# Dependent steps of VectorE and ScalarE become items of their own, in an eight-core decoder trunk

**Trace summary.** The page is one execution under the profiler, slowest core; times in us unless marked ns, Lnnn a source line. Parts: engine busy times, 40 slices in busy tenths (PEclk is TensorE's granted clock), DMA queues, the critical chain, the costliest instruction groups (busy, mean ns, idle before and its releaser), DMA issues.

```text
span 2599.9 us, 51201 instructions; the slowest of 8 cores (2570.8 to 2600.1 us)
## 1 busy us (share of the span) xinstructions
PE 2321.9 (89%) x14844; PEld 1233.3 (47%) x14844; DVE 1814.8 (70%) x3323; ACT 1602.7 (62%) x2913; POOL 807.2 (31%) x1010
## 2 busy tenths in 40 slices
PE   5757898999888999799999999999999999979976
PEld 2423443444334544345566555545554555445555
DVE  5986997687668777976697556666567666666562
ACT  3474665454866476437699567657586686566652
POOL 2363245222443244443222102120122011165540
PEclk8878999999999999699999999999999999989988
DMA  8766699999899999888647743444444534588987
GB/s 163 184 144 179 137 192 188 199 214 180 174 240 169 212 196 228 243 243 270 190 153 244 250 140 138 140 144 163 143 152 136 191 140 128 162 280 287 303 274 236
DMA packets 123421, 503.78 MB, mean 194 GB/s; under 512 B 13824, under 2 KB 14352, under 8 KB 113936
## 3 DMA queue, kind: packets, MB, share of 16 engines
q1 hardware_dynamic: 101808, 420.04, 50.4%
q0 software_dynamic: 21344, 80.48, 21.7%
HBM read 505.24 MB, written 111.35 MB: 237 GB/s over the span
## 4 chain that ended last, share of the span: by engine, by line
PE 53%; DVE 16%; DMA 13%; issue 9%; ACT 5%; POOL 3%; DVEq 1%; SPq 0%; ACTq 0%; POOLq 0%
PE bank L1199 53%; DMA wf_s<-wbf 6%; DVE xc L1970 4%; DVE h L1970 2%; DMA wm_s<-wbf 1%; DMA hbx_s<-hin 1%; DVE xc L1967 1%; ACT L1544 1%; DMA gh_s<-Sng 1%; DVE h L1962 1%; DMA hbx_s<-hsp 1%; DVE Sx L1970 1%; DMA wm_s<-wts 1%; DMA Sng<-st_gh 1%; DVEq L715 1%
## 5 line engine op out<-in xcount | busy, mean ns | idle before, releaser
L1199 PE MATMUL bank<-hbx_s,wm_s 128*128 128x512 bf16 (+1 forms) x3040 | 625.7, 355 | 38.3 <-DMA wm_s<-wts 24.7
L1199 PE MATMUL bank<-hbm_s,wf_s 128*128 128x512 bf16 (+1 forms) x2560 | 519.8, 357 | 41.7 <-DMA wf_s<-wbf 18.6
L1199 PE MATMUL bank<-hid_s,wf_s 128*128 128x512 bf16 (+1 forms) x2560 | 502.8, 352 | 17.9 <-DMA wf_s<-wbf 11.4
L1199 PEld LDWEIGHTS bank<-hbx_s,wm_s 128*128 128x128 bf16 x3040 | 280.0, 100 | 315.3 <-issue 62.0
L1544 ACT ACT_TABLE_LOAD x266 | 341.3, 1283 | 68.8 <-PE bank L1199 33.3
L1199 PEld LDWEIGHTS bank<-hbm_s,wf_s 128*128 128x128 bf16 x2560 | 235.7, 101 | 277.7 <-issue 65.7
L1199 PEld LDWEIGHTS bank<-hid_s,wf_s 128*128 128x128 bf16 x2560 | 232.3, 99 | 257.0 <-issue 35.6
L1199 PE MATMUL bank<-yT_s,wm_s 128*128 128x512 bf16 (+1 forms) x1280 | 253.5, 358 | 29.4 <-POOL yT_s L2383 23.8
L1546 ACT ACTIVATE rl<-bank 128x512 f32<-128x512 f32 (+1 forms) x320 | 165.8, 533 | 180.9 <-PE bank L1199 168.9
L1962 DVE TENSOR_TENSOR hid_s<-bank,rl 128x512 bf16<-128x512 f32 (+1 forms) x256 | 147.4, 591 | 143.0 <-ACT rl L1546 139.8
L1970 DVE SCALAR_TENSOR_TENSOR xc<-u,pcol_s,xc 128x512 f32<-128x512 f32 (+2 forms) x288 | 190.5, 661 | 31.6 <-DVE xc L1970 1.4
(11 more groups left out here) (270 smaller groups left out, 4025.7 us busy)
## 6 DMA issues: line engine op xcount, KB each, us to landing
wf_s<-wbf SPq DMA_DIRECT2D x288, 512.0 KB, 6.2
wm_s<-wbf SPq DMA_DIRECT2D x284, 512.0 KB, 6.2
wbf<-wts POOLq DMA_DIRECT2D x68, 512.0 KB, 16.2
wf_s<-wts POOLq DMA_DIRECT2D x32, 512.0 KB, 11.8
wbf<-wf_s SPq DMA_DIRECT2D x32, 512.0 KB, 11.5
wm_s<-wts POOLq DMA_DIRECT2D x26, 512.0 KB, 10.3
wbf<-wm_s SPq DMA_DIRECT2D x26, 512.0 KB, 9.2
h<-hin SPq DMA_DIRECT2D x4, 2048.0 KB, 12.3
```

What stands on the lines that cost most here:

```text
L1199: return e.matmul(out, lhsT=lhsT, rhs=rhs, start=start, stop=stop)
```

**Old kernel.**

| what | value |
|---|---|
| time, median of 3 runs | 2603.9 us (2600.14 to 2610.43) |
| the profiled execution | 2602.5 us, span 2599.9 us |
| spans of the 8 cores | 2570.8 to 2600.1 us |
| TensorE matmul busy | 2321.9 us (89%) |
| VectorE busy | 1814.8 us (70%), 3323 instructions |
| ScalarE busy | 1602.7 us (62%), 2913 instructions, of them 266 table loads, 341.3 us |
| GpSimd busy | 807.2 us (31%) |
| chain that ended last | TensorE 53%, VectorE 16%, DMA 13%, issue 9%, ScalarE 5%, GpSimd 3% |

**Reference program.**

```
def _trunk(h, segs, states, p):                        # DEPTH = 2, D_MODEL = 1024, D_FF = 4096
    for layer in range(DEPTH):
        if layer % 2 == 0:                             # Mamba-2 SSD heads and RG-LRU blocks
            mixed, new = _even_mixer(h, segs, ..., p, j)
        else:                                          # GLA heads and HGRN2 heads
            mixed, new = _odd_mixer(h, segs, ..., p, j, layer)
        h = _layer_norm(ALPHA * h + mixed, p['ln1_g'][layer], p['ln1_b'][layer])
        h = _layer_norm(ALPHA * h + _sq_relu_mlp(h, p['mlp_w1'][layer], p['mlp_w2'][layer]), ...)
    return h, ...

def _even_mixer(h, segs, st, p, j):
    u = h @ p['w_in_even'][j]
    z, xbc, dt_raw, rg_gate, rg_x = jnp.split(u, EVEN_SPLIT, axis=-1)
    xbc, ssd_conv_new = _causal_dwconv(xbc, ...)       # 4 taps
    xbc = jax.nn.silu(xbc)
    ...
    dt = softplus(dt_raw + bias); a = -exp(a_log)
    y, ssd_new = _run_segments(_ssd_chunked, segs, (xs, dt, dt * a, bm, cm), s0)
    y_ssd = _rms_norm((y + d * xs) * jax.nn.silu(z), ...)
    xr, rg_conv_new = _causal_dwconv(rg_x, ...)        # 4 taps
    r, i = sigmoid(xb @ rg_wa + ba), sigmoid(xb @ rg_wx + bx)
    log_a = -RG_C * r * softplus(-lambda)
    hs, rg_new = _rglru_scan(exp(log_a), sqrt(-expm1(2 * log_a)) * (i * xr), s_rg)
    y_rg = hs * jax.nn.gelu(rg_gate)
    return concatenate([y_ssd, y_rg]) @ p['w_out_even'][j], ...

def _sq_relu_mlp(h, w1, w2):
    return jnp.square(jax.nn.relu(h @ w1)) @ w2
```

**Patch.** Items that held several dependent instructions are cut at the dependences, so each step is an item and other work can be listed between two of them. The instructions of the computation, their shapes and their number stay. The lists of all four compute engines and of the DMA queue, and the table of PSUM banks, are new as a whole. Some waits of the `dt` chain name the step really needed instead of the last of the former item.

```
     if key == "dve_cv":
-        return "a0 a1 a2 a3 b0 b1 b2 conv" if last else "b0 b1 b2 conv"
+        return "a0 b0 | a1 b1 | a2 b2 | a3 conv" if last else "b0 | b1 | b2 | conv"
     if key == "dve_s2":
-        return "c0 c" if last else "c0 c1 c2 c3 c4 c5 c6 c"
+        return "c0 c" if last else "c0 c1 | c2 c3 | c4 c5 | c6 c"
     if key == "dve_dt":
-        return ("la b hi r1 mid lo1 lo2 lo neg tlp tl | dt te dx" if last else "la b hi r1 mid lo1 lo2 lo neg tl | dt te dx")
+        return "la | b | hi | r1 | mid lo1 | lo2 | lo | neg | " + ("tlp tl" if last else "tl") + " | dt | te | dx"
     if key == "dve_rg2":
-        one = "g{0} | w{0} i{0} j{0} k{0} s{0} f{0} c{0}" if last else "g{0} | w{0} s{0} c{0}"
+        one = "g{0} | w{0} i{0} j{0} k{0} | s{0} | f{0} c{0}" if last else "g{0} | w{0} | s{0} | c{0}"
     if key == "dve_c1":
-        return "scan | q | k | l0 l" if last else "scan l0 l sub | q | k"
+        return "scan | q | k | l0 l" if last else "scan | l0 l | sub | q | k"
     if key == "dve_c3":
-        return "s" if last else "s0 s1 s2 s"
+        return "s" if last else "s0 | s1 | s2 | s"
     if key == "dve_c5":
-        return "g0 g1 y0 y" if gla else "g0 y"
+        return "g0 | g1 | y0 | y" if gla else "g0 | y"
-    "act_dt": "x d | te"      "act_gn": "q0 | q1 | q2 | q | l x"      "act_c5": "l x"
+    "act_dt": "x | d | te"    "act_gn": "q0 | q1 | q2 | q | l | x"    "act_c5": "l | x"
-    "act_rg1": "e0 | e1 | r0 | i0 | r1 | i1 | a0 q0 | a1 q1 | l0 | l1 | w0 | w",
+    "act_rg1": "e0 | e1 | r0 | i0 | r1 | i1 | a0 | q0 | a1 | q1 | l0 | l1 | w0 | w",
-    FIXED.update({"act_ls" + _s: "q", "act_lnA" + _s: "m t | l e", "dve_lnA" + _s: "v",
+    FIXED.update({"act_ls" + _s: "q", "act_lnA" + _s: "m t | l | e", "dve_lnA" + _s: "v",
...
     (dve_program, the convolution)
+                        if m == 0:
+                            ts(o, src(3), pc("cw", 4 * c + 3), ALU.mult, pc("cb", c), ALU.add).then_inc(me, 1)
+                        else:
+                            w.wait_ge(*at("dve_cv", p, i, "%s%d" % (t, m - 1)))
+                            stt(o, src(3 - m), pc("cw", 4 * c + 3 - m), o, ALU.mult, ALU.add).then_inc(me, 1)
```

The head of ScalarE's list, before and after:

```
-cv.0 cv.1 cv.2 sl.0 sl.1 dt.0.d sl.2 cv.3 dt.0.te cv.4 sl.3 cv.5 z.0 s1.0.d1 cb.0 s2.0.eb sl.4 s2.0.b0 s1.0.d0 dt2.0.t bt.0 sl.5 s2.1.eb dt2.0.e z.1
+cv.0 cv.1 dt.0.x dt.0.d sl.0 cv.2 sl.1 cv.3 cv.4 sl.2 sl.3 dt.0.te s1.0.d1 cv.5 sl.4 s2.0.eb dt2.0.e cb.0 s2.0.b0 s2.1.eb s1.0.d0 dt2.0.t z.0 bt.0
```

More of the change, by code:

```diff
@@ L569 @@
+su.1 c1.1.b c1.1.e km.1 c1.2.e c1.2.b su.2 su.3 km.2 c1.3.b c1.3.e su.4 su.5 km.3 c0a.4 c1.4.e c1.4.b su.6 su.7 c0a.5 km.4 c1.5.e c1.5.b su.8 c0a.6
+km.5 c1.6.b c1.6.e su.9 c0a.7 km.6 su.10 c1.7.e km.7 c1.7.b su.11 c0a.8 c1.8.e c1.8.b km.8 su.12 c0a.9 c1.9.b c1.9.e c0a.10 km.9 su.13 lsf.1 c1.10.e
+c1.10.b km.10 c0a.11 c1.11.e c1.11.b su.14 lsf.3 lsf.5 lsf.7 km.11 su.15 lsm.1 lsm.3 lsm.5 lsm.7 lsf.1 lsf.3 lsf.5 lsf.7
 """,
     "sp": """
[L571 removed]
@@ L598 @@
+wf.20 wf.21 wf.22 wf.23 wf.24 wf.25 wf.26 wf.27 wf.28 wf.29 wf.30 wf.31 hs.0
 """,
@@ L1573, in act_program @@
                     x, te = V["dr"][0], V["dr"][3]
-                    if part == "d":
+                    if part == "x":
                         w.wait_ge(*at("pe_dt", p, 0, "d"))
@@ L1578, in act_program @@
                         act(x[0:80, :], ps(kind, p, i)[0:80, 0:n], AF.Exp, "le", bias=pc("dtb")[0:80]).then_inc(me, 1)
+                    elif part == "d":
                         w.wait_ge(*at("act_dt", p, 0, "x"))
@@ L1689, in act_program @@
                     act(V["eblS"][:, :], ps(kind, p, i, "e")[:, 0:16], AF.Exp, "et").then_inc(me, 1)
-                elif kind == "gn" and part != "x":
+                elif kind == "gn" and part[0] == "q":
                     k = ("q0", "q1", "q2", "q").index(part)
@@ L1695, in act_program @@
                     act(yT_of(p)[:, 4 * i + k, :], V["Y"][k][:, :], AF.Square).then_inc(me, 1)
-                elif kind == "gn":
+                elif kind == "gn" and part == "l":
                     w.wait_ge(*at("pe_gn", p, i, "s"))
@@ L1705, in act_program @@
                 elif kind == "rg1":
-                    j, t = 1 if part in ("e1", "r1", "i1", "q1", "l1", "w") else 0, i % 2
+                    j, t = 1 if part in ("e1", "r1", "i1", "a1", "q1", "l1", "w") else 0, i % 2
                     blk = 2 * i + j
@@ L1743, in act_program @@
                         act(I[:, :], ps(kind, p, i, "i%d" % j)[:, 0:n], AF.Tanh, "gt", scale=0.5, bias=dc("hbx", blk)).then_inc(me, 1)
-                    elif part[0] == "q":
+                    elif part[0] == "a":
                         w.wait_ge(*at("act_rg1", p, i, "r%d" % j))
                         act(A[:, :], A[:, :], AF.Exp, "le", scale=dc("sch", blk), bias=dc("sch", blk)).then_inc(me, 1)
+                    elif part[0] == "q":
                         w.wait_ge(*at("act_rg1", p, i, "a%d" % j))
@@ L1783, in act_program @@
                         act(r, b1[:, 0:n], AF.Square, scale=1.0 / D).then_inc(me, 1)
-                    else:
+                    elif part == "l":
                         w.wait_ge(*at("dve_lnA" + s, p, 0, "v"))
                         act(r, r, AF.Ln, "le", bias=LN_EPS).then_inc(me, 1)
+                    else:
                         w.wait_ge(*at("act_lnA" + s, p, 0, "l"))
@@ L1932, in act_program @@
                     dv = 256 if i < 4 else 128
-                    w.wait_ge(*at("pe_c5", p, i, "s"))
-                    q = back(p, i, 1)
-                    if q:
-                        w.wait_ge(*at("dve_c5", *q, "y"))
                     r = V["rs"][:, :]
-                    act(r, ps(kind, p, i)[:, 0:n], AF.Ln, "le", scale=1.0 / dv, bias=RMS_EPS).then_inc(me, 1)
-                    w.wait_ge(*at("act_c5", p, i, "l"))
-                    act(r, r, AF.Exp, "le", scale=-0.5).then_inc(me, 1)
+                    if part == "l":
+                        w.wait_ge(*at("pe_c5", p, i, "s"))
+                        q = back(p, i, 1)
+                        if q:
+                            w.wait_ge(*at("dve_c5", *q, "y"))
+                        act(r, ps(kind, p, i)[:, 0:n], AF.Ln, "le", scale=1.0 / dv, bias=RMS_EPS).then_inc(me, 1)
+                    else:
+                        w.wait_ge(*at("act_c5", p, i, "l"))
+                        act(r, r, AF.Exp, "le", scale=-0.5).then_inc(me, 1)
                 elif kind == "p1":
@@ new lines, in dve_program @@
+                    if part == "la":
+                        w.wait_ge(*at("act_dt", p, 0, "d"))
+                        if middle:
+                            w.wait_ge(*at("pe_s2", p - 1, 7, "u"))
+                            w.wait_ge(*at("dve_rg2", p - 1, 2, "c1"))
+                        ts(r[0:80, :], x[0:80, :], dc("a")[0:80], ALU.mult).then_inc(me, 1)
+                    elif part == "b":
+                        w.wait_ge(*at("dve_dt", p, 0, "la"))
+                        scan(bb[0:80, :], rst[0:80, :], r[0:80, :], 0.0).then_inc(me, 1)
+                    elif part == "hi":
+                        w.wait_ge(*at("dve_dt", p, 0, "b"))
+                        if middle:
+                            w.wait_ge(*at("pe_s1", p - 1, 7, "g0"))
+                            w.wait_ge(*at("pe_s1", p - 1, 7, "g1"))
+                            w.wait_ge(*at("pe_s2", p - 1, 7, "e"))
+                            w.wait_ge(*at("dve_rg2", p - 1, 2, "c0"))
+                        e.tensor_copy(out=bsp[0:80, :], in_=bb[0:80, :]).then_inc(me, 1)
+                    elif part == "r1":
+                        w.wait_ge(*at("dve_dt", p, 0, "hi"))
+                        tt(r[0:80, :], bb[0:80, :], bsp[0:80, :], ALU.subtract).then_inc(me, 1)
+                    elif part == "lo1":
+                        w.wait_ge(*at("dve_dt", p, 0, "r1"))
+                        e.tensor_copy(out=bsp[32:64, :], in_=r[32:64, :]).then_inc(me, 1)
+                        e.tensor_copy(out=nbsp[64:80, :], in_=r[64:80, :]).then_inc(me, 1)
+                    elif part == "lo2":
+                        w.wait_ge(*at("dve_dt", p, 0, "lo1"))
+                        tt(r[64:80, :], r[64:80, :], nbsp[64:80, :], ALU.subtract).then_inc(me, 1)
+                    elif part == "lo":
+                        w.wait_ge(*at("dve_dt", p, 0, "lo2"))
+                        e.tensor_copy(out=bsp[64:80, :], in_=r[64:80, :]).then_inc(me, 1)
+                    elif part == "neg":
+                        w.wait_ge(*at("dve_dt", p, 0, "mid"))
+                        w.wait_ge(*at("dve_dt", p, 0, "lo"))
+                        ts(nbsp[0:80, :], bsp[0:80, :], -1.0, ALU.mult).then_inc(me, 1)
+                    elif part == "tl":
+                        w.wait_ge(*at("dve_dt", p, 0, "b"))
+                        if middle:
+                            w.wait_ge(*at("pool_rg2", p - 1, 2, "y1"))
+                        if last:
```

(161 more changed lines are left out.)

876 lines of the change are left out of this document (440 added, 436 removed), and 34 rows, old and new, of tables (BANKS, FIXED).

**After the run.** The edit cost 1.7% of the run time.

| | before | after |
|---|---|---|
| time, median of 4 runs each | 2607.16 us | 2649.93 us |
| ratio after / before | | 1.017, 95% interval 1.0121 to 1.0218 |
| VectorE busy | 1814.8 us | 1779.2 us |
| TensorE busy | 2321.9 us | 2326.5 us |
| ScalarE's table loads | 266 | 272 |

A forecast was written before the change was run, and what follows sets the result against it. The prediction took TensorE to bound the kernel from 1200 us on, and VectorE's dependent chain to bound layer 0's mixer passes. It summed 2604 - 28 - 5 + 5 to about 2576 us, range 2540 to 2612.

The forecast's parts named there:

- + 5 for what the reshuffled lists lose elsewhere: Outside the counted gains, the newly ordered lists were allowed to cost 5 us.
- the 28 us of gain: Layer 0's four mixer passes: of 85 us VectorE time saved, a third was estimated on the path, 28 us.
- a third of VectorE's saving lies on the path: Layer 0's passes: DMA and the mixer's own latency bound part of them, so 28 of 85 us counts.
- The saving per dependent step: VectorE: about 0.2 us comes free per dependent step with other work between; 108 steps, 22 us per layer-0 pass.
- The three dependent taps: VectorE's convolution taps: three take 2.46 us, 0.82 us each, against independent instructions starting 0.60 us apart.
- the gain shows in layer 0's first passes: Layer 0's mixer passes run through VectorE's chain while TensorE is busy only 125.55 of the first 200 us.
- At most 5 us: Layer 1: VectorE's freed time is hidden under TensorE, so the gain there is at most 5 us.
- strongest way to the other side: More table switches and misjudged DMA landings stall TensorE, giving about 2625 us; slower by over 0.5% had chance 0.14.
- more table loads: ScalarE: items between Exp, Ln and Gelu steps force 40 more loads at 1.28 us, 51 us, half on the path.
- misjudged landings of DMA pieces: TensorE-bound passes: the new order misjudges when DMA pieces land, so TensorE stalls where it did not; no separate size.
- the 2625 us: Whole kernel's time if the slower outcome came true, with half of 51 us of ScalarE table loads on the path.

**Why the prediction was wrong.**

The prediction was 2576 us (2540 to 2612), faster with 0.66; it is 2649.93 us, 1.7% slower.

- The main cause of the slowdown is DMA traffic that no longer fits the lists. GpSimd issues 68 casts of layer 1's weights, DRAM to DRAM, beside layer 0, and their places in its list were new too. Without the casts (layer 1 then loads layer 0's stored weights, and its results are other numbers) the old kernel takes 0.9849 and the changed one 0.9878 of the old time. So the casts cost 39 us in one and 76 us in the other, 37 of the 43 us. With the new cast places alone, the old kernel took 1.5 to 2.2% more. With half of the third pass's casts moved out of it, that pass of the changed kernel fell from 355 to about 302 us.
- The step that failed is the term "+ 5 for what the reshuffled lists lose elsewhere", together with the 28 us of gain counted over layer 0's four passes of 512 tokens. No row stood behind the 5. Measured, these four passes changed by -15, 0, +57 and +12 us. In the third, TensorE idled 67 us instead of 33 and its granted clock fell from 0.97 to 0.92. In the trace before the change the DMA engines are busy for 0.94 to 0.95 of the third and fourth pass; in the prediction "DMA" only helps to say why a third of VectorE's saving lies on the path, and what a new order of DMA issues might cost there is no term.
- The saving per dependent step, some 0.2 us, was right, partly by luck. The three dependent taps take 2.46 us from the first start to the last end, so with 0.74 us for the last they start 0.86 us apart and not 0.82; and the rows set them against another kind of instruction, 0.60 us apart. A tap followed by independent work of its own kind is followed after 0.67 us, as here in the changed kernel, so 0.19 us is saved:

```profile
834.30 0.74 DVE L2039 SCALAR_TENSOR_TENSOR xc<-u,pcol_s,xc 128x512 f32<-128x512 f32 x1
834.97 0.74 DVE L2039 SCALAR_TENSOR_TENSOR h<-h,pcol_s,lnrstdf 128x512 f32<-128x512 f32 x1
```

- The Trainium skill, "VectorE: DVE Perf Modes", section "The DRAIN you can't avoid", says that the next operation waits for the pipe to empty, and that one which is not held starts earlier. For the second half the trace before agrees: independent instructions of 0.69 us start 0.60 us apart.
- That setting steps apart makes the kernel faster was right too. VectorE's idle time before the convolution taps fell from 31.6 to 6.9 us, and with the taps of each convolution put back to back the changed kernel took 1.0282 of the old time instead of 1.017, some 29 us more. VectorE itself then lost about 17 us (2.8 us busy, 14.5 us idle before the taps), half of 0.2 us for each of the 181 pairs; what makes up the rest stays open. Its fall in busy time from 1814.8 to 1779.2 us does not show this step, as it is 1782.0 us with the taps back to back.
- That the gain shows in layer 0's first passes was right for the first, 229 us against 244; the second was 247 us as before. "At most 5 us" in layer 1 was too low: its five passes (the sixth to the tenth) are 14 us shorter together, the sixth 195 us against 202 and the eighth 265 against 270.
- It is the fit of casts to lists, and no single place. With the casts put back behind their old compute items the changed kernel took 1.0176, no gain: its third pass still issued 33 of them, against 34 in the changed kernel and 29 in the old one. Half of the third pass's casts moved to the sixth pass, or to the sixth and seventh, cost those passes most of what the third gained (1.0145 and 1.013). The new order of SyncE's own list was not tried by itself, so how much of the misfit is its part is not shown.
- The prediction's strongest way to the other side named two things, more table loads and misjudged landings of DMA pieces. The second came true, though in layer 0's third pass and not where it was put, in the passes bound by TensorE, and it had no price of its own: the 2625 us were worked out from 40 table loads alone (half of 51 us on 2604 us is nearer 2630). Table loads rose by 6 (7.7 us of ScalarE): that part was wrong.
- The 8 us that remain between the two kernels without casts are within the intervals. Without casts the new lists win 23 us in the first two passes and lose 18 and 22 us in the third and fourth (the 18 are moved work, the 22 are for the most part idle time of TensorE), then recover some. In the fourth pass TensorE waits for VectorE and ScalarE, longest 5.5 us for a late step of the dt chain; listing the first nine steps of that chain together left the pass at 279 us. What else in the lists makes it wait stays open.

**What to carry to other kernels.**

When lists of several engines are made anew together, cost the DMA issues in them as carefully as the compute. Read the DMA share of each stage first: here the loss fell where it was 0.94 to 0.95 before the change, in passes where TensorE was busy for nine tenths of the time. Background transfers are part of the schedule; time both schedules once without them, as here, to see how much of a difference is theirs, and count how many fall into each stage, as their cost need not be proportional. And cut a large regeneration into parts that can be measured alone: here the setting apart of taps was a gain of about 1%, hidden under losses of nearly 3%.

**What the runs showed that was not expected.**

- The same 68 casts cost 39 us with one set of lists and 76 us with another. Loads of 512 KB took 13.7 us (median) in a stretch of 60 us with ten casts, and 3.9 us in the same stretch without casts; the casts took 29.3 us there against 16.1 over the run.
- In the third pass of the changed kernel the first 17 casts cost about 7 us and the next 17 some 47 us (295, 302 and about 349 us with none, 17 and 34).
- Twelve casts in a pass with a mean DMA share of 0.45 made it 15 to 27 us longer, by core.
- TensorE's waits are paid twice. In the changed third pass it idled 34 us more, and its granted clock fell from 0.97 to 0.92 of 2.4 GHz; with half of the casts gone the clock was back at 0.97.
